# A Conformer, sparse-attention and expert trunk in f32: the split weights' buffers placed 64 bytes further in their partitions

## What was changed

Two tensors of 64 bytes in a partition, which nothing reads or writes, are asked for: one between `raw` and `hi`, one behind `lo`. So `hi` starts at byte 49,216 of each partition and not 49,152, and `lo` 64 bytes further likewise; both started at a multiple of 128 bytes and now don't. `raw` stays, and everything behind `lo` moves by 128 bytes. No instruction is added, taken away or put elsewhere.

```diff
@@ -29,6 +29,7 @@
 CHUNK = 2048
+HALF_LINE = 16
 ARENA = 15424
@@ -80,8 +81,10 @@
         self.raw = sb("raw", [P, RAWS, CHUNK])
+        self.half_line0 = sb("half_line0", [P, HALF_LINE])
         self.hi = sb("hi", [P, PARTS, CHUNK], F32R)
         self.lo = sb("lo", [P, PARTS, CHUNK], F32R)
+        self.half_line1 = sb("half_line1", [P, HALF_LINE])
         self.h = sb("h", [P, TC, D])
```

## The computation

```python
def reference(x, ...):
    h = x
    for layer in range(DEPTH):                      # DEPTH = 2
        if layer < N_A_LAYERS:                      # layer 0
            h = h + conformer_conv(rmsnorm(h, a_norm[i]), a_w_in[i], a_dw[i], ...)
        else:                                       # layer 1
            h = h + nsa_attention(rmsnorm(h, b_norm[i]), b_w_in[i], b_q_norm[i], b_w_out[i], shared)
        h = h + moe_ffn(rmsnorm(h, ffn_norm[layer]), router_w, router_bias,
                        moe_w1[layer], moe_w3[layer], moe_w2[layer])
        if layer == N_A_LAYERS - 1:
            shared = nsa_shared_kv(h, ...)
    return h

def moe_ffn(h, router_w, router_bias, w1, w3, w2):
    ...
    for e in range(N_EXPERTS):
        y = (jax.nn.silu(hf @ w1[e]) * (hf @ w3[e])) @ w2[e]
        out = out + gate[:, e:e + 1] * y
```

## Where the time went without the edit

| | before |
|---|---|
| median of 3 runs | 927.54 us (926.49 to 928.05) |
| the profiled execution: its own time | 928.1 us |
| the profiled execution: span | 926.2 us |
| TensorE matmul busy | 880.2 us (95%) |
| VectorE busy | 733.8 us (79%) |
| ScalarE busy | 574.2 us (62%) |
| mean granted clock of TensorE | 0.973 |
| bytes read from HBM | 232.25 MB |

### One profiled run, no edit

How to read it: one execution, slowest core, us unless ns; L and a number is a source line. 1 busy time by engine, 2 the same in 40 slices (tenths; PEclk the granted TensorE clock), 3 DMA queues, 4 the chain that set the end, 5 groups by cost and what they waited for, 6 DMA issues and landing times. The chain is left out here.

```text
span 926.2 us, 12289 instructions
## 1 busy us (share of the span) xinstructions
PE 880.2 (95%) x4944; PEld 738.1 (80%) x4944; DVE 733.8 (79%) x783; ACT 574.2 (62%) x551; POOL 10.8 (1%) x30
## 2 busy tenths in 40 slices
PE   5999799999999999998999899899999999999997
PEld 5987678888888888886888688678888888888885
DVE  3688757888988988985865757757888988988984
ACT  4342446777777777773735734356777777777771
POOL 3000000000000000000000000000000000000000
PEclk7998899999999999999899899999999999999999
DMA  6956131899999999995574200041999999999961
GB/s 226 314 174 206 48 135 48 294 367 380 364 374 380 360 372 372 351 396 211 172 238 181 92 2 1 28 156 46 338 366 365 383 381 374 364 379 373 363 261 48
DMA packets 110064, 238.13 MB, mean 257 GB/s; under 512 B 7530, under 2 KB 19340, under 8 KB 110002
## 3 DMA queue, kind: packets, MB, share of 16 engines
q1 hardware_dynamic: 107968, 235.64, 70.6%
q10 hardware_dynamic: 2034, 1.63, 0.7%
HBM read 232.25 MB, written 1.05 MB: 252 GB/s over the span
## 5 line engine op out<-in xcount | busy, mean ns | idle before, releaser
L214 DVE TENSOR_TENSOR lo<-raw,hi 128x2048 fp32r<-128x2048 f32 x218 | 498.9, 2290 | 93.5 <-ACT hi L208 90.3
L208 ACT CAST hi<-raw 128x2048 fp32r<-128x2048 f32 x218 | 417.2, 1914 | 171.3 <-PE ps L161 160.5
L159 PE MATMUL ps<-hi,moe_xg_hi 128*128 128x512 f32 x512 | 203.1, 397 | 1.8 <-PE ps L161 1.8
L161 PE MATMUL ps<-hi,moe_xg_lo 128*128 128x512 f32 x512 | 199.7, 390 | 0.0
L160 PE MATMUL ps<-lo,moe_xg_hi 128*128 128x512 f32 x512 | 199.5, 390 | 0.0
L159 PEld LDWEIGHTS ps<-hi,moe_xg_hi 128*128 128x128 f32 x512 | 96.1, 188 | 23.5 <-DVE moe_gu L998 4.2
L161 PEld LDWEIGHTS ps<-hi,moe_xg_lo 128*128 128x128 f32 x512 | 96.2, 188 | 20.6
L160 PEld LDWEIGHTS ps<-lo,moe_xg_hi 128*128 128x128 f32 x512 | 96.3, 188 | 18.9
L159 PE MATMUL ps<-hi,moe_gut_hi 128*128 128x512 f32 x256 | 99.6, 389 | 0.0
L160 PE MATMUL ps<-lo,moe_gut_hi 128*128 128x512 f32 x256 | 99.6, 389 | 0.0
L161 PE MATMUL ps<-hi,moe_gut_lo 128*128 128x512 f32 x256 | 99.6, 389 | 0.0
(11 more groups left out here) (318 smaller groups left out, 1065.6 us busy)
## 6 DMA issues: line engine op xcount, KB each, us to landing
raw<-in_moe_w SPq DMA_DIRECT2D x192, 1024.0 KB, 6.3
raw<-in_a_w_in SPq DMA_DIRECT2D x8, 1024.0 KB, 9.0
raw<-in_w_kv SPq DMA_DIRECT2D x6, 1024.0 KB, 7.3
raw<-in_a_w_out SPq DMA_DIRECT2D x4, 1024.0 KB, 7.0
raw<-in_b_w_in SPq DMA_DIRECT2D x4, 1024.0 KB, 5.2
raw<-in_b_w_out SPq DMA_DIRECT2D x4, 1024.0 KB, 5.3
conv_arena<-conv_arena ACTq DMA_DIRECT2D x40, 35.5 KB, 2.8
h<-in_x SPq DMA_DIRECT2D x2, 512.0 KB, 7.0
```

The costliest lines, as they stand in the source:

```text
L159: pe.matmul(out, x[0], w[0], start=start, stop=False)
L161: return pe.matmul(out, x[1], w[0], start=False, stop=stop)
L208: self.nc.scalar.copy(self.M.hi[:, n % PARTS], self.M.raw[:, n % RAWS]).then_inc(self.hi, self.counted(n))
L214: eng.tensor_tensor(self.M.lo[:, x], self.M.raw[:, n % RAWS], self.M.hi[:, x], ALU.subtract).then_inc(self.lo, self.counted(n))
```

## Measured

Change in run time: +1.4%.

| | before | after |
|---|---|---|
| median | 927.06 us | 939.94 us |
| lowest to highest | 926.49 to 928.05 (4 runs) | 939.81 to 941.5 (4 runs) |
| span of the profiled execution | 926.2 us | 938.1 us |

The kernel became slower: the ratio is 1.0142, with a 95% interval from 1.0124 to 1.0159, so 12.9 us by the medians. A fourth run of the kernel before is counted here. In the two profiled executions TensorE's granted clock differs a little, 0.973 before and 0.981 after on the mean, and their spans lie 11.9 us apart.

A forecast was written before the change was run, and what follows sets the result against it. The prediction took TensorE to bound the expert stretches, with ScalarE and VectorE idling enough to absorb 30 and 36 ns a chunk. The sum was 0 on the path, so 927.5 us, range 925.8 to 932.0.

The forecast's parts named there:

- What bounds the kernel: In the long expert stretches TensorE sets the time, busy for 149.70 of 150.00 us between 150 and 300 us.
- ScalarE and VectorE have room: Per expert chunk of 2.7 us, ScalarE needs 1914 ns and VectorE 2290 ns; 30 and 36 ns more fit their idling.
- I expect the spacing to stay: Expert matmuls stay about 226 ns apart, 213 ns of it columns, hardly any left for address cost; 0 on the path.
- The way to slower: Expert matmuls' moving run touches 17 lines, not 16: 13 ns each, 31 us, or 1 to 2 us; chance 0.23.

## Looking back

### Why the prediction was wrong

The prediction was 927.5 us, within 925.8 to 932.0, from an unchanged distance between TensorE's matmuls; the kernel took 939.94 us.

**The main cause.** TensorE's matmul in this kernel streams the weights and, from another tensor, loads the activations that rest in the array. How quickly one matmul follows another depends on where the two lie in a partition against each other. Their place below is the moving operand's start minus the resting one's, modulo 256 bytes. Before the change they were a multiple of 256 bytes apart in all of the experts' work, and 512-column matmuls started 227.2 ns apart. The change moved the weights by 64 bytes and the activations by 128, and the distance became 233.3 ns, at the same granted clock of 1.00. Over 2304 expert matmuls that is 14.1 us; 96 more of the convolution's output add 0.6, and the attention stage and the convolution's input, which got 0.7 and 1.1 us quicker, take some back. The sum is 12.9 us, and 927.06 us became 939.94 (ratio 1.0142, 1.0124 to 1.0159). With the activations moved along by the same 64 bytes the kernel took 927.74 us, ratio 1.0007 (0.9993 to 1.0022), though the weights lay at the very addresses of the changed kernel. With the weights where they had been and everything behind them, the activations too, 64 bytes further, it took 941.16 us (ratio 1.0155, 1.0124 to 1.0187).

**What bounds the kernel: right.** The prediction said that TensorE sets the time of the expert stretches. It is busy for 149.70 of 150.00 us in both kernels, with 672 matmul records in them where there were 688.

**ScalarE and VectorE have room: right.** A cast takes 1907 ns (1914 before) and a subtraction 2290 ns (2290 before); the change costs them nothing, and they wait longer for TensorE. Where the high part lies against the raw weights made no difference at these 64 bytes: with everything behind the raw weights 64 bytes further it was the same as after the change, and the kernel took 927.74 us.

**"I expect the spacing to stay": this step failed.** The prediction reasoned that 213 ns of about 226 are columns at 2.4 GHz and that the rest left hardly any room for a cost by address. The 213 ns agree with the trace, in which 512 columns take 227.2 ns and 256 take 120.9, so 0.415 ns for a column, one in a cycle of 2.4 GHz. But a cost by address comes on top of them and needs no room, and the rest was no fixed cost: it went from 13.9 to 20.0 ns. The step looked only at the moving operand and put the resting one at nothing without a reason. Its load takes 188 ns for 128 columns and runs beside the matmuls:

```profile
L160 PEld LDWEIGHTS ps<-lo,moe_xg_hi 128*128 128x128 f32 x512 | 96.3, 188 | 18.9
```

With the moving operands left where they were and the resting ones 64 bytes further, the whole loss is there (941.16 us).

**The way to slower: priced as the wrong thing.** The prediction gave slower a chance of 0.23. Its reason was a seventeenth line of 128 bytes for each run of 2048, 13 ns for a matmul and 958 us, or a cycle or two each and 1 to 2 us. The direction came, at 6.1 ns and 12.9 us, but not for that reason, and no run shows such a line. A run that starts 64 bytes off costs nothing when the other operand lies 64 off too, and when every operand of the experts started at a multiple of 128, with the activations 128 bytes further, the kernel still took 940.15 us (ratio 1.0147, 1.0124 to 1.017).

**The evidence lay in the trace of before.** The attention stage had its activations at 64 bytes against the weights, and its 512-column matmuls started 229.1 ns apart where the experts' started 227.2. In the profile's groups that is a mean of 397, 392 and 388 ns for its three matmuls beside 397, 390 and 390, which is easily taken for nothing; the start-to-start distances of one stage against another show it. It would have given a slower kernel, though too small a price: 1.9 x 2304 ns = 4.4 us.

The Trainium skill bears on this in two places. "TensorE: Matmul & The Clock Gate", section "Back-to-back issue gap", says that in a stream of weight loads and matmuls the spacing is set by both operations. The trace agrees in kind: 227 to 234 ns at 512 columns, by where the two operands lie. "SBUF — State Buffer", section "Who interferes with whom", gives TensorE two read ports, one for each operand, and calls them independent, and says that only the port pair that VectorE and GpSimd share causes contention. The measurement differs: with no instruction changed, the place of TensorE's two operands against each other alone makes 927.74 or 939.94 us, so the two operands don't come in independently of each other; the measurement decides.

**What stays open.** The order of the places isn't explained: at 512 columns the spacing is 227 ns at 0, 229 at 64, 232.4 at 128, and 233 to 234 at 32, 160, 192 and 224. With the low part of the gathered activations alone moved by 64 bytes, the matmul that has it in the array lost 7.0 ns and its two neighbours 1.1 and 1.8, at 932.82 us in all. So the cost follows the operand that was displaced, but whether its load or the stream waits isn't shown, and why 256 bytes are the period isn't either.

### What to carry to other kernels

Where fp32r matmuls of 512 columns with a fresh resting operand each follow one another without a gap, place the moving and the resting tensors a multiple of 256 bytes apart in the partition; it costs at most some bytes of padding, and it was worth 1.4% here. A small tensor that is put between two large ones moves all that is behind it, so after such an edit compare the start-to-start distance of the main matmuls with that of before, not only their count or TensorE's busy share, which stayed at 149.70 of 150.00 us. A round address alone is no safety: 128 bytes of shift cost as much as 64.

### What the runs showed of the hardware that was not expected

- The cost is of the pair, not of an address: 227.2 ns with both operands where they were or both 64 bytes further, and 233.3 ns with the resting one 64 bytes further than the moving one, modulo 256, whether the moving one was displaced by 64 and the resting one by 128 (ratio 1.0142) or the resting one alone by 64 (1.0155).
- The side counts: in the attention stage the distance was 227.1 ns at place 0, 229.1 at 64 and 233.3 at 192, which is 64 bytes the other way.
- At 256 columns, with the weights resting and the activations moving, the order is another: 118.0 ns at places 32 and 64 are quicker than 120.9 at place 0 (121.2 in another run at place 0). The 120.4 at 128 and 121.3 at 96 don't stand out from place 0. The best place for one shape isn't the best for another.
